# Norms taken token tile by token tile, with the matmuls on both sides reordered, in a two-layer hybrid decoder

### What is the reference?

```python
for l in range(DEPTH):
    proj = x @ w_in[l]
    ...
    mix = jnp.concatenate([ml_out, at_out], -1) @ w_out[l]
    x = layer_norm(ALPHA * x + mix, ln1_g[l], ln1_b[l])
    if l % 2 == 0:
        ffn = swiglu(x, ffn_w_gate[j], ffn_w_up[j], ffn_w_down[j])
    else:
        ffn = moe_ffn(x, moe_w_router[j], moe_b_router[j], moe_w_gate[j], moe_w_up[j], moe_w_down[j])
    x = layer_norm(ALPHA * x + ffn, ln2_g[l], ln2_b[l])
```

### What does the change do?

The three norms run tile by tile (norm_by_tile instead of layer_norm): tile 0 is normed in full before the sums of tile 1 are formed, and between tile 1's statistics and its norm VectorE makes tile 0's low parts. The last chunks of the out-projection and of the dense down-projection are ordered with tile 0 first. The transposes of the last dense hidden unit move up behind the first chunk of the unit before. The first products behind the first and the second norm are taken by tile, with tile 1's transposes (and four keep_clock matmuls ahead of them) between those of tile 0 and tile 1. ScalarE starts each tile's inverse root just ahead of that tile's evacuation (ahead, of_tile). The counts of the keep_clock matmuls stay as they are.

```diff
-            def x_transposes(stage, of_tile=None):
-                for t in range(T):
+            def x_transposes(stage, of_tile=None, tiles=range(T), filler=0):
+                for t in tiles:
                     if stage:
...
                             of_tile(0)
-                        keep_clock((12, 0 if of_tile else 4)[t], 0)
+                        keep_clock((12, 0 if of_tile else 4)[t], filler)
                         pe.wait_ge(x_ready, (stage - 1) * T + t + 1)
...
-            def split_columns(l, i, banks, first, last):
+            def split_columns(l, i, banks, first, last, tiles=range(T)):
...
                 pe.wait_ge(lo_ok, run.count(i + 1))
-                for t in range(T):
+                for t in tiles:
                     if i < 2:
...
                         r.then_inc(proj_t0[l], 1)
-                r.then_inc(w_read, 1)
+                if T - 1 in tiles:
+                    r.then_inc(w_read, 1)
...
-                for i in range(4):
+                if l:
+                    split_columns(l, 0, bank[0:2], True, False, (0,))
+                    x_transposes(2, tiles=(1,), filler=3)
+                    split_columns(l, 1, bank[0:2], False, True, (0,))
+                    split_columns(l, 0, bank[0:2], True, False, (1,))
+                    split_columns(l, 1, bank[0:2], False, True, (1,))
+                for i in range(2 * l, 4):
                     split_columns(l, i, bank[i // 2 * 2:i // 2 * 2 + 2], i % 2 == 0, i % 2 == 1)
...
                     i.then_inc(w_read, 1)
+                at_transposes(1)
                 pe.wait_ge(xs_lo, XS_MIX[l] + 3)
...
                     projected(0, 2, c)
-                at_transposes(1)
-                for c in range(2):
-                    i = projected(1, 2, c)
-                i.then_inc(w_read, 1)
                 pe.wait_ge(xs_lo, XS_MIX[l] + 4)
...
                 for c in range(2):
+                    i = projected(1, 2, c)
+                i.then_inc(w_read, 1)
+                for c in range(2):
                     i = projected(1, 3, c)
...
                 i.then_inc(w_read, 1)
-                x_transposes(2 * l + 1, logits if l else None)
+                if l:
+                    x_transposes(3, logits)
+                else:
+                    x_transposes(1, tiles=(0,))
...
+                def last_downs(i):
+                    for t in range(tiles):
+                        for c, n, k in ((i - 1, 1, 2), (i, 0, 2)):
+                            pe.wait_ge(lo_ok, run.count(c + 1))
+                            if c == i:
+                                pe.wait_ge(ht_lo, base + n_units)
+                            for half in range(2):
+                                r = product(bank[4 + 2 * t + half][:, :], run, c,
+                                            lambda kk: [hs[:, t, m, 2 * n + kk, :] for m in range(2)], k,
+                                            slice(half * CH, (half + 1) * CH), False, c == i)
+                            if t == T - 1:
+                                r.then_inc(w_read, 1)
+                            elif c == i:
+                                r.then_inc(tile0_mm, 1)
+                def first_gates(chunks):
+                    for t in range(tiles):
+                        if t:
+                            x_transposes(1, tiles=(t,), filler=3)
+                        for n, i in enumerate(chunks):
+                            pe.wait_ge(lo_ok, run.count(i + 1))
+                            pe.wait_ge(xs_lo, XS_DENSE + 2 * t + n + 1)
+                            r = product(bank[t][:, 0:w], run, i, lambda kk: x_of(t, 4 * n + kk), run.shapes[i][0],
+                                        slice(0, w), n == 0, n == len(chunks) - 1)
+                            if t == T - 1:
+                                r.then_inc(w_read, 1)
                 for part, u, chunks in stops:
                     w = width(u)
-                    if part == "down" and u == n_units - 1 and tiles == T:
-                        transposes(u)
+                    if part == "gate" and tiles == T and u == 0:
+                        first_gates(chunks)
+                        continue
+                    if part == "down" and tiles == T and u >= n_units - 2:
+                        if u == n_units - 1:
+                            last_downs(chunks[0])
+                            continue
+                        chunks = chunks[0:1]
                     if part == "gate":
...
                                                 u == n_units - 1 and n == len(chunks) - 1)
-                                if tiles == T and t == 0 and u == n_units - 1 and n == len(chunks) - 1:
-                                    r.then_inc(tile0_mm, 1)
                             else:
-                                if tiles == T and part == "gate" and u == 0:
-                                    pe.wait_ge(xs_lo, XS_DENSE + 2 * t + n + 1)
                                 r = product(bank[(0 if part == "gate" else 2) + t][:, 0:w], run, i,
...
                             transposes(u - 1)
-                        if part == "down" and n == 0 and u == n_units - 2 and tiles == 1:
+                        if part == "down" and n == 0 and u == n_units - 2:
                             transposes(n_units - 1)
...
                       lambda t, k: [xs[:, m, k, t * P:(t + 1) * P] for m in range(2)], lambda u: DENSE[u][1])
-                x_transposes(2)
+                x_transposes(2, tiles=(0,))
...
-            def x_evacuate(stage, then=None):
+            def x_evacuate(stage, then=None, ahead=None):
...
                     for t in range(T):
+                        if ahead and part is not xT:
+                            ahead(t)
                         for h in range(2):
...
-            def norm_rsqrt(l, which):
-                for t in range(T):
-                    rsqrt_start(l, 2 + T * which + t, mv[:, t, 1:2], rs[:, t:t + 1])
             def split_hi(run, i):
...
                 run = in_run(l)
-                for i in (2, 3):
+                for i in (3,) if l else (2, 3):
                     split_hi(run, i)
...
                 mix_hi(3)
-                for i in range(2):
-                    split_hi(turn_run(0) if l else dense_run(), i)
-                norm_rsqrt(l, 0)
+                split_hi(turn_run(0) if l else dense_run(), 0)
+                def of_tile(t):
+                    rsqrt_start(l, 2 + t, mv[:, t, 1:2], rs[:, t:t + 1])
+                    if t == 0:
+                        split_hi(turn_run(0) if l else dense_run(), 1)
+                        if l == 0:
+                            split_hi(dense_run(), 2)
                 if l == 0:
-                    x_evacuate(1)
+                    x_evacuate(1, ahead=of_tile)
                 else:
                     for t in range(T):
+                        of_tile(t)
                         act.wait_ge(x_ready, 2 * T + t + 1)
...
-            def units(run, stops, base, n_units, tiles, width, last, second_gate=None, last_up=None):
+            def units(run, stops, base, n_units, tiles, width, last, second_gate=None, last_up=None, done=2):
...
                 for part, u, chunks in stops:
-                    if part == "down" and u == n_units - 1 and tiles == T:
-                        hidden(u)
                     for n, i in enumerate(chunks):
-                        if i + 2 < last:
+                        if done <= i + 2 < last:
                             split_hi(run, i + 2)
...
                             hidden(u - 1)
-                        if part == "down" and n == 0 and u == n_units - 2 and tiles == 1:
+                        if part == "down" and n == 0 and u == n_units - 2:
                             hidden(n_units - 1)
...
                 silu_tables()
-                units(run, dense_stops(), 0, len(DENSE), T, lambda u: DENSE[u][1], N_DENSE)
+                units(run, dense_stops(), 0, len(DENSE), T, lambda u: DENSE[u][1], N_DENSE, done=3)
                 exp_ln_tables()
-                for i in range(2):
-                    split_hi(in_run(1), i)
-                norm_rsqrt(0, 1)
-                x_evacuate(2)
+                split_hi(in_run(1), 0)
+                def of_tile(t):
+                    rsqrt_start(0, 2 + T + t, mv[:, t, 1:2], rs[:, t:t + 1])
+                    if t == 0:
+                        split_hi(in_run(1), 1)
+                        split_hi(in_run(1), 2)
+                x_evacuate(2, ahead=of_tile)
...
-            def layer_norm(l, which, src, sums=None):
-                for t in range(T):
-                    s = [step(sums(t, h)) if sums else None for h in range(2)]
+            def norm_by_tile(l, which, residual, of_tile):
+                for t in range(T):
+                    s = [step(residual(t, h)) for h in range(2)]
                     for h in range(2):
-                        if sums:
-                            after(s[h])
```

(40 more changed lines are left out.)

### What does the profiler show before the change?

How to read it: one execution, slowest core, us unless ns; L and a number is a source line. 1 busy time by engine, 2 the same in 40 slices (tenths; PEclk the granted TensorE clock), 3 DMA queues, 4 the chain that set the end, 5 groups by cost and what they waited for, 6 DMA issues and landing times.

```text
span 1511.7 us, 18869 instructions
## 1 busy us (share of the span) xinstructions
PE 1481.6 (98%) x7113; PEld 1226.8 (81%) x7113; DVE 1204.7 (80%) x1191; ACT 930.1 (62%) x777; POOL 22.7 (2%) x27
## 2 busy tenths in 40 slices
PE   8999999999999999999999999999999999999995
PEld 8868888888858888888878888888888888888884
DVE  4885644436785898898898899889889889889887
ACT  5443443325543477777777777767777777777773
POOL 1010000000000000000000000000000000000000
PEclk9999999999999999999999999999999999999997
DMA  9433555535324399999999999999999999999991
GB/s 342 162 125 123 195 172 189 195 120 195 113 94 147 135 347 368 371 353 374 346 342 363 376 356 367 376 329 344 375 374 346 378 344 348 376 364 359 371 372 64
DMA packets 171746, 430.47 MB, mean 285 GB/s; under 512 B 6752, under 2 KB 23264, under 8 KB 155392
## 3 DMA queue, kind: packets, MB, share of 16 engines
q1 hardware_dynamic: 170688, 423.29, 77.8%
q0 software_dynamic: 960, 5.86, 1.0%
HBM read 428.08 MB, written 1.05 MB: 284 GB/s over the span
## 4 chain that ended last, share of the span: by engine, by line
PE 91%; DVE 5%; issue 2%; DMA 1%; ACT 1%; SPq 0%; DVEq 0%; ACTq 0%
PE bank L561 25%; PE bank L563 25%; PE bank L562 25%; PE bank L548 4%; PE bank L850 2%; DMA ring<-w_in 1%; PE bank L517 1%; PE bank L595 1%; PE bank L596 1%; PE bank L925 1%; PE bank L597 1%; PE bank L938 1%; PE bank L714 1%; DVE work L1719 1%; DVE split L1328 1%
## 5 line engine op out<-in xcount | busy, mean ns | idle before, releaser
L1328 DVE TENSOR_TENSOR split<-ring,split 128x2048 fp32r<-128x2048 f32 (+1 forms) x397 | 900.4, 2274 | 211.1 <-ACT split L1055 210.7
L1055 ACT CAST split<-ring 128x2048 fp32r<-128x2048 f32 (+1 forms) x397 | 753.6, 1900 | 240.5 <-PE bank L563 231.4
L561 PE MATMUL bank<-split,xs 128*128 128x512 f32 (+3 forms) x1248 | 484.8, 388 | 7.8 <-DVE hs L1605 4.1
L563 PE MATMUL bank<-split,xs 128*128 128x512 f32 (+3 forms) x1248 | 477.5, 383 | 0.0
L562 PE MATMUL bank<-split,xs 128*128 128x512 f32 (+3 forms) x1248 | 476.6, 382 | 0.0
L561 PEld LDWEIGHTS bank<-split,xs 128*128 128x128 f32 x1248 | 235.2, 188 | 52.7 <-issue 5.2
L563 PEld LDWEIGHTS bank<-split,xs 128*128 128x128 f32 x1248 | 234.4, 188 | 44.9
L562 PEld LDWEIGHTS bank<-split,xs 128*128 128x128 f32 x1248 | 234.8, 188 | 41.5
L561 PE MATMUL bank<-split,hs 128*128 128x512 f32 x536 | 209.5, 391 | 1.4 <-DVE hs L1605 1.4
L563 PE MATMUL bank<-split,hs 128*128 128x512 f32 x536 | 208.6, 389 | 0.0
L562 PE MATMUL bank<-split,hs 128*128 128x512 f32 x536 | 208.6, 389 | 0.0
(11 more groups left out here) (208 smaller groups left out, 914.8 us busy)
## 6 DMA issues: line engine op xcount, KB each, us to landing
ring<-moe_gate SPq DMA_DIRECT2D x112, 1024.0 KB, 7.1
ring<-moe_up SPq DMA_DIRECT2D x112, 1024.0 KB, 7.3
ring<-moe_down SPq DMA_DIRECT2D x112, 1024.0 KB, 6.8
ring<-w_in SPq DMA_DIRECT2D x16, 1024.0 KB, 8.0
ring<-ffn_gate SPq DMA_DIRECT2D x11, 1024.0 KB, 5.0
ring<-ffn_up SPq DMA_DIRECT2D x11, 1024.0 KB, 5.0
ring<-ffn_down SPq DMA_DIRECT2D x11, 1024.0 KB, 5.0
ring<-w_out SPq DMA_DIRECT2D x8, 1024.0 KB, 4.7
```

The source lines that it names most:

```text
L561: mm(o, ah, hi[:, kk, cols], start=first and kk == 0, stop=False)
L563: r = mm(o, al, hi[:, kk, cols], start=False, stop=last and kk == k - 1)
L1055: copy(run.parts(i)[0], run.raw(i)[:, 0:k * n].rearrange("p (k n) -> p k n", k=k)).then_inc(hi_ok, 1)
L1328: tt(lo, run.raw(i)[:, 0:k * n].rearrange("p (k n) -> p k n", k=k), hi.bitcast(F32), ALU.subtract).then_inc(lo_ok, 1)
```

### What were the times without the change?

| what | value |
| --- | --- |
| time, median of 3 runs | 1514.4 us (1513.21 to 1515.05) |
| the profiled execution's own time | 1513.46 us |
| its span in the trace | 1511.7 us |
| TensorE matmuls busy (page, part 1) | 1481.6 us, 98% |
| VectorE busy | 1204.7 us, 80% |
| ScalarE busy | 930.1 us, 62% |
| chain that ended last: TensorE's share | 91% |
| granted clock of TensorE, 147.7 to 159 us, 347.4 to 360 us and 491 to 504.9 us | 1.00 |

### What happened to the run time?

About level: a run takes 0.33% more time than it did.

The changed kernel takes 1519.35 us, median of 20 runs (1515.32 to 1521.9), against 1513.96 us (1511.7 to 1518.68) for the kernel before on the same chips. The ratio is 1.0033, 95% interval 1.0026 to 1.004: it is slower by about 5.0 us by the ratio, and by 5.4 us by the two medians. The profiled executions took 1518.84 us (span 1517.0) and 1513.46 us (span 1511.7).

What follows compares the result with a forecast made beforehand. The prediction took TensorE to set the time around the norms, part of its work being in-order fillers. First, second and third norm summed to +1.8 - 1.1 + 2.2 = +2.9 us, giving 1517.3 us, range 1514.0 to 1519.8.

Steps and rivals of the forecast that it cites:

- Its terms, 498.34 + 1.06 + 0.8 + 0.6 + 2.6: Third norm: xg copy's start, its duration, then finishing tile 1's root and applying its norm on VectorE; ready near 503.2.
- the term for the third norm, +2.2 us: Third norm: tile 1's late inverse root delays its transposes, and the router's serial chain behind them, by 2.2 us.
- +1.8 us forecast: First norm: exposed chains of about 1 us per tile and 0.2 us more wait, against waits of 0.2 and 0.3 gone.
- A further wait of 0.2 us: First norm: tile 0's second chunk waits 0.2 us more, as low parts and a weight split precede tile 1's norm.
- -1.1 us forecast: Dense end and second norm: waits that go outweigh the new ones, net 1.1 us faster.
- The terms of that forecast (-1.40, -1.5, +1.1, +0.8): Second norm: down-product wait and waits before both tiles' transposes go; new waits before tile 0's products and for chunk 1.
- The wait for chunk 1's low part: Second norm: a new wait of 0.8 us, as this low part stands behind tile 1's norm on VectorE.
- tile 0's early norm: First norm: tile 0 is ready under twelve kept fillers (5.34 us); its transposes start only 0.2 us earlier.
- The other side: First-norm chains absorbed, late root costs 1 us, second norm's gain prevails: 1513.6 us; faster by over 0.2% had chance 0.07.

### Why was the prediction right on the direction, and short by half on the third norm?

The forecast was 1517.3 us, 2.9 us slower, with a range of 1514.0 to 1519.8. The measured median is 1519.35 us, slower by 5.0 us by the ratio of 1.0033 and by 5.4 us by the medians: inside the range, on the forecast side, and nearly twice as far.

**The main cause.** The kernel is slower because the change moves tile 1's inverse root at the norm behind layer 1's out-projection (the third norm) to a place on ScalarE behind tile 0's evacuation and its copy to xg. That evacuation waits for transposes which stand behind twelve filler matmuls on TensorE, which nobody reads. So the root starts 7.8 us after the first filler instead of 2.4, tile 1 is normed late, TensorE idles 2.14 us, and its granted clock falls to 0.50. That stage took 19.03 us instead of 14.43. With both roots started ahead of tile 0's evacuation, and all the rest of the change kept, the kernel took 1512.86 us, the same as before the change (ratio 0.9993, 0.9981 to 1.0005). With the late root alone put into the old kernel it took 1518.16 us against 1514.0 (ratio 1.002, 1.0008 to 1.0033).

**Right: who would be late, and nearly by how much.** The forecast said that the root is bound to the fillers through the evacuation, and that tile 1's transposes would start 2.2 us later than in the kernel before, at 503.2 instead of 501.0. (Its terms, 498.34 + 1.06 + 0.8 + 0.6 + 2.6, give 503.4.) Counted from the first filler of that norm they started at 9.91 us in the kernel before and at 11.76 in the changed one, 1.85 us later. With the late root alone put into the old kernel they started at 12.14, 2.23 us later, as forecast; the rest of the change takes some 0.4 us off, as tile 0's transposes no longer wait for its norm (with all of the change but the late root the stage took 14.00 us instead of 14.43).

**Wrong: the term for the third norm, +2.2 us.** It measured +4.60: 1.87 for the delay and 2.73 for a lower clock behind it. The sum priced the wait as idle time and let TensorE go on at full clock after it. It left out what the chip grants an engine that has just stood idle. With four fillers in the gap and nothing made ready sooner, the stage fell from 19.03 to 16.30 us and the kernel from 1519.35 to 1515.21 us. So the lower clock cost 2.7 us of that stage in this execution; in the two other traces with a gap of 2.1 us there (stages of 18.24 and 17.98 us) it cost 1.6 and 1.7 us. The Trainium skill, page "TensorE: Matmul & The Clock Gate", section "What's actually happening", says that a gate in front of the array sets its clock by how busy the engine has been recently. By that rule the gap makes the matmuls behind it slow, and the trace agrees: 0.50 in the windows from 503.2 to 508 us, and four fillers in 3.62 us instead of 1.89. Not every gap of this size does it (last section). The stage in front of the router is a bad place for it, as VectorE waits for these matmuls (2.46 us of idle time before the logits, 0.51 before the change).

**Right: the norm behind layer 0's out-projection (the first), +1.8 us forecast, +1.73 measured.** Two chains from transposes over ScalarE's copy to VectorE's low part came into view, 1.13 and 1.06 us, since nothing else was left for TensorE there, and waits of 0.19 and 0.34 us went. A further wait of 0.2 us, forecast for tile 0's second chunk, did not come.

**Nearly right: the end of the dense stage and the norm behind it (the second), -1.1 us forecast.** The terms of that forecast (-1.40, -1.5, +1.1, +0.8) add up to -1.0. The restructured end of the dense stage is 1.68 us shorter (25.82 to 24.14 us where the clock held), and the second norm 0.15 us longer: -1.5 us together. The wait for chunk 1's low part was 0.42 us, not 0.8. In the changed kernel's profiled execution only -0.19 of the 1.68 shows, as the clock fell in the middle of that stage (last section).

**Right: where the change's gain was held.** The forecast said that tile 0's early norm would lie unused under the fillers ahead of its transposes. With six fillers instead of twelve at the first two norms, these stages got 2.57 and 2.55 us shorter and the kernel took 1511.37 us, faster than before the change (ratio 0.9976, 0.9962 to 0.9989).

**The other side.** The named way to a faster kernel was that the two chains at the first norm are absorbed and the late root costs only 1 us. Neither happened.

**What stays open.** The changed kernel and the one with both roots started early differ by 6.5 us in their medians, and by 5.03 us in the third norm of their traces. The other 1.5 us is of the size of one fall of the clock in the dense stage, which one of the two traces has and the other not. Where the clock falls in the other executions no kept trace shows; of those only the time and the mean granted clock are on record. The mean clock goes with the time: the five executions of the changed kernel at 0.994 or 0.995 took 1515.32 to 1517.06 us, and the fifteen at 0.993 or less 1517.79 to 1521.9. So some executions seem to have been spared one of the two falls; which one is not shown. In the same way the kernel with the wait filled is 4.1 us below the changed one by the medians, and only 2.7 us of that are traced to the third norm.

### What carries over to other kernels?

When work is re-cut by tile, look on every engine's list at what the small serial operations (an inverse root of 0.5 us) now stand behind; here one of them got behind a copy that waits for another engine's fillers. Fillers count as work for the engine's order: if data becomes ready earlier, their number has to shrink with it, or the time is not gained. And price an idle gap on TensorE twice, once as the gap and once as the slower matmuls that may follow it (1.6 to 2.7 us here behind a gap of 2.1), and fill it if it can't be closed.

### What did the runs show of the hardware that was not expected?

The same idle gap does not always bring the clock down, and the clock can fall without a gap. In the dense stage each of the six kernels has a gap of 2.36 us on TensorE in front of the last unit's up products, which no edit touches. In three executions the clock fell behind it, in three it did not. Windows of seven microseconds that start at the end of the gap, within 0.4 us, in the kernel before, the changed one, and the one with the late root alone:

```profile
323.00:330.00 7.00, 7.00 (x53) 6.79 (x54) 3.04 (x3) 1.92 (x2) 0.00 (x0) 1.00 0.34 107
```

```profile
323.00:330.00 7.00, 6.67 (x43) 6.68 (x44) 2.56 (x2) 1.36 (x1) 0.00 (x0) 0.76 0.32 98
```

```profile
323.00:330.00 7.00, 7.00 (x48) 7.00 (x47) 2.29 (x1) 0.71 (x1) 0.00 (x0) 0.76 0.37 109
```

It fell also where the wait was filled at the third norm (0.76 over 7 us), and it held with the roots early and with half the fillers (1.00). Each fall cost 1.46 to 1.49 us of the stage (27.28 - 25.82, 25.63 - 24.14). Near the end of the program each of the six has a gap of 2.09 us. In the changed kernel the clock was 1.00 for the five microseconds behind it, and the eight matmuls there took 2.08 us; with the roots early it was 0.50 at once, and they took 3.66 us. With the wait filled the clock fell at 95.7 us in the mixer of layer 0, with no idle time on TensorE in the ten microseconds before. At the third norm the gap of 2.1 us brought the clock down in all three executions that had it, and 0.30 us of idle time did not; the stage with the fallen clock took 17.98, 18.24 and 19.03 us in those three, as the lower clock lasted longer or shorter. The Trainium skill's page "TensorE: Matmul & The Clock Gate", section "What's actually happening", says that the number of slow matmuls at a kernel's start varies from run to run. The granted clock is 1.00 over the first 15 us of all six traces, so no run here shows that at a start; in mid-kernel these traces show a spread of this kind.
